# Output projection of two token mixers: one weight unit's matmuls for the second token tile moved behind the first tile's end

### Which function is being tuned?

```python
for i in range(DEPTH):
    hn = rmsnorm(h, mix_norm[i])
    h = h + hybrid_mixer(hn, w_in[i], ..., w_out[i], cos, sin)
    hn = rmsnorm(h, ffn_norm[i])
    if i % 2 == 0:
        h = h + swiglu(hn, dense_w_gate[j], dense_w_up[j], dense_w_down[j])
    else:
        h = h + moe_swiglu(hn, router[j], exp_w_gate[j], exp_w_up[j], exp_w_down[j])
return rmsnorm(h, final_norm)
```

### What does the change do?

`w_out`'s order becomes 12/0, 12/1, 13/0, 14/0, 15/0, 13/1, 14/1, 15/1. The wait for ScalarE's copy `t_cp`, which frees the banks of tile 1, comes ahead of 12/1 as before. `run(20)` becomes `run(18)`: the transposes of tile 0 stand two pieces sooner, and three pieces of 15/1 behind them. In `norm` of ScalarE, for i = 1 and 3, tile 0's hi parts come ahead of unit 17's hi split; in `norm` of VectorE, for i = 1, tile 0's lo parts come ahead of unit 17's lo split. Normalisation 2 keeps its order.

```diff
             def norm(i, next_unit):
 
                 squares(i, 0)
-                hi_unit(act, next_unit)
+                if i == 2:
+                    hi_unit(act, next_unit)
                 normed_hi(i, 0)
+                if i != 2:
+                    hi_unit(act, next_unit)
                 squares(i, 1)
                 normed_hi(i, 1)
...
                 scale(i, 0)
-                if i < 3:
+                if i == 2:
                     lo_unit(dve, next_unit)
                     normed_lo(i, 0)
+                    residual(i, 1, end)
+                elif i == 1:
+                    normed_lo(i, 0)
+                    lo_unit(dve, next_unit)
                     residual(i, 1, end)
                 else:
                     residual(i, 1, end)
...
                     yield from w_out(n0 + 12, 0, 0)
-                    yield from w_out(n0 + 13, 1, 0)
                     pe.wait_ge(t_cp, 2 * L + 1)
                     yield from w_out(n0 + 12, 0, 1)
-                    yield from w_out(n0 + 13, 1, 1)
+                    yield from w_out(n0 + 13, 1, 0)
                     pe.wait_ge(conv_lo, L + 1)
                     yield from w_out(n0 + 14, 2, 0)
                     pe.wait_ge(oT_lo, 2 * (L + 1))
                     yield from w_out(n0 + 15, 3, 0)
+                    yield from w_out(n0 + 13, 1, 1)
                     yield from w_out(n0 + 14, 2, 1)
                     yield from w_out(n0 + 15, 3, 1)
...
-                run(20)
+                run(18)
                 norm(2 * L + 1, 0)
                 whole(pieces)
```

### What does the profiler show before the change?

How to read it: one execution, slowest core, us unless ns; L and a number is a source line. 1 busy time by engine, 2 the same in 40 slices (tenths; PEclk the granted TensorE clock), 3 DMA queues, 4 the chain that set the end, 5 groups by cost and what they waited for, 6 DMA issues and landing times.

```text
span 1467.6 us, 18391 instructions
## 1 busy us (share of the span) xinstructions
PE 1418.3 (97%) x6914; PEld 1159.9 (79%) x6915; DVE 1147.7 (78%) x1072; ACT 941.3 (64%) x874; POOL 73.2 (5%) x60
## 2 busy tenths in 40 slices
PE   8999999999997899999999999999999999999996
PEld 5887888877875688888888888888888888888884
DVE  5756554556566698988888888888888888888996
ACT  4644434344633577777777777777777777777773
POOL 1130000001120000000000000000000000002000
PEclk9999999999998899999999999999999999999998
DMA  8434555542334499999999999999999999999991
GB/s 330 166 114 158 196 193 191 184 168 115 144 139 163 185 379 381 376 370 385 372 381 372 361 394 372 372 380 377 385 359 386 393 364 383 380 367 401 413 360 49
DMA packets 63232, 438.70 MB, mean 299 GB/s; under 512 B 7151, under 2 KB 7297, under 8 KB 11954
## 3 DMA queue, kind: packets, MB, share of 16 engines
q1 hardware_dynamic: 59042, 423.27, 75.2%
q0 software_dynamic: 4112, 14.35, 2.6%
HBM read 431.29 MB, written 6.29 MB: 298 GB/s over the span
## 4 chain that ended last, share of the span: by engine, by line
PE 90%; DVE 5%; ACT 2%; issue 2%; DMA 1%; SPq 0%; DVEq 0%; ACTq 0%
PE ps L1523 49%; PE ps L1547 24%; PE ps L1297 3%; PE ps L1399 3%; PE ps L1312 2%; PE ps L1539 2%; PE ps L1274 1%; DVE w_lo L309 1%; ACT w_hi L304 1%; PE ps L1286 1%; PE ps L1388 1%; DMA raw<-in_stream 1%; PE ps L1255 1%; DVE big L792 1%; PE ps L1637 0%
## 5 line engine op out<-in xcount | busy, mean ns | idle before, releaser
L309 DVE TENSOR_TENSOR w_lo<-raw,w_hi 128x2048 fp32r<-128x2048 f32 x400 | 920.3, 2301 | 209.1 <-ACT w_hi L304 198.4
L304 ACT ACTIVATE w_hi<-raw 128x2048 fp32r<-128x2048 f32 x400 | 764.7, 1913 | 130.0 <-PE ps L1547 97.9
L1523 PE MATMUL ps<-w_hi,xT_hi 128*128 128x512 f32 x1056 | 424.6, 402 | 2.2 <-DVE w_lo L309 1.7
L1523 PE MATMUL ps<-w_lo,xT_hi 128*128 128x512 f32 x1056 | 414.0, 392 | 0.0
L1523 PE MATMUL ps<-w_hi,xT_lo 128*128 128x512 f32 x1056 | 412.2, 390 | 0.0
L1523 PEld LDWEIGHTS ps<-w_lo,xT_hi 128*128 128x128 f32 x1056 | 198.5, 188 | 44.0
L1523 PEld LDWEIGHTS ps<-w_hi,xT_hi 128*128 128x128 f32 x1056 | 198.8, 188 | 40.5 <-DVE w_lo L309 1.9
L1523 PEld LDWEIGHTS ps<-w_hi,xT_lo 128*128 128x128 f32 x1056 | 199.4, 189 | 38.5
L1547 PE MATMUL ps<-w_hi,aT_hi 128*128 128x512 f32 x524 | 207.0, 395 | 0.0
L1547 PE MATMUL ps<-w_lo,aT_hi 128*128 128x512 f32 x524 | 204.2, 390 | 0.0
L1547 PE MATMUL ps<-w_hi,aT_lo 128*128 128x512 f32 x524 | 204.0, 389 | 0.0
(11 more groups left out here) (266 smaller groups left out, 1052.3 us busy)
## 6 DMA issues: line engine op xcount, KB each, us to landing
raw<-in_stream SPq DMA_DIRECT2D x400, 1024.0 KB, 6.8
outs<-work POOLq DMA_DIRECT2D x7, 512.0 KB, 7.5
gain<-in_gains POOLq DMA_DIRECT2D x4, 512.0 KB, 5.6
h<-in_x SPq DMA_DIRECT2D x2, 512.0 KB, 6.8
raw<-in_stream SPq DMA_DIRECT2D x2, 512.0 KB, 6.9
tokens<-big POOLq DMA_DIRECT2D x2, 512.0 KB, 2.9
out<-big SPq DMA_DIRECT2D x4, 256.0 KB, 2.0
cst<-in_consts SPq DMA_DIRECT2D x1, 581.0 KB, 11.1
```

Source lines behind the costliest of these rows:

```text
L304: nc.scalar.activation(w_hi[:, n % SPLIT, :], raw[:, n % RAW, :], ACT.Copy).then_inc(hi_done, 1)
L309: nc.vector.tensor_tensor(w_lo[:, n % SPLIT, :], raw[:, n % RAW, :], w_hi[:, n % SPLIT, :].bitcast(F32), ALU.subtract).then_inc(lo_done, 1)
L1523: last = nc.tensor.matmul(ps[:, 4 + s, :], (xT_hi, xT_lo)[xp][:, k, x * P:(x + 1) * P], w((n + half), wp, kk * 512, (kk + 1) * 512), start ...
```

### What were the times without the change?

| | |
|---|---|
| median of three runs | 1470.23 us (1469.21 to 1470.39) |
| the profiled execution | 1469.4 us |
| its span, first to last instruction | 1467.6 us |
| TensorE matmuls busy | 1418.3 us, 97% |
| VectorE / ScalarE busy | 1147.7 us, 78% / 941.3 us, 64% |
| mean granted TensorE clock | 0.987 of 2.4 GHz |
| all matmuls of line 1399 on the chain | 3% of the span |

### What did the forecast say?

TensorE, 90% of the last-ending chain, was taken to set the end. Delays of 7.2 us (mixer 0) and 7.8 us (mixer 1) took 1469.4 to 1484.4 us, plus 0.8 to the median: 1485.2 us, range 1481.5 to 1489.0.

### Did it help?

The kernel now needs 1.0% more time.

The median is 1484.34 us (1483.81 to 1486.51, five runs) beside 1470.39 us of the kernel before (five runs on the same chip): a ratio of 1.0102, interval 1.0091 to 1.0114, so 13.4 to 16.8 us more. The profiled execution took 1483.92 us. The forecast was 1485.2, range 1481.5 to 1489.0: slower, as forecast.

What follows compares the result with a forecast made beforehand.

Steps and rivals of the forecast that it cites:

- Tile 0 ends 2.75 us sooner, at no cost: Output projection: tile 0's last matmul moves from 131.65 to 128.90 us; unit 15's splits are ready in time.
- Unit 16 waits for unit 13, and tile 0's residual for unit 16: Late buffer holds unit 16's split, which holds tile 0's residual: 4.3 us late in mixer 0, 4.5 in mixer 1.
- the first rival: Unit 16's split not in the way: mixer 0's tile 1 residual 1.0 us late, mixer 1 nothing, 1471.3 us; chance 6%.
- TensorE's gaps: TensorE idles ahead of tile 0's transposes: 5.6 us in mixer 0, 5.8 us in mixer 1.
- Mixer 0, 7.2 us: Tile 1's residual in mixer 0 comes 7.2 us late, with bounds of 6.5 and 9.0 us.
- The clock's part: In mixer 0 the transposes take 0.65 us more, on the clock fallen in the gap.
- The upper bound: Mixer 0, 9.0 us: the clock falls once more in the gap before tile 1's transposes, losing 1.8 us.
- With the old `norm` 1.92 us less would be lost: Mixer 0: in the old order unit 17's hi split would lie in the wait for tile 0, saving 1.92 us.
- Mixer 1, 7.8 us: Tile 1's residual waits for TensorE's slow matmuls: 7.8 us late, between 5.9 at full clock and 8.5 slow throughout.
- Between the mixers nothing: Only the two mixers' delays, 7.2 and 7.8 us, enter the sum; no term stands between them.
- The sum: 7.2 + 7.8 = 15.0 us, added to the profiled execution's 1469.4 us, gives 1484.4 us.

Runs made afterwards that it cites:

- the second: Kernel before with only the new order of splits against tile 0's parts in `norm`, old matmul order: 1473.61 us, 1.0026.
- the fifth experiment: Changed kernel with 22 unread matmuls filling TensorE's gap ahead of tile 0's transposes in both mixers: 1482.99 us, 1.0096.
- The first experiment: Changed kernel with the old `norm` on both engines, keeping the new order of `w_out`'s matmuls: 1483.08 us, 1.0087.
- the third: Changed kernel with unit 16's hi split moved behind tile 0's squares and its lo split behind tile 0's scaling: 1471.19 us, 1.0006.
- fourth: Changed kernel, orders kept, with unit 16 split into two buffers of its own so it waits for no unit 13 matmul: 1471.24 us, 1.0007.
- seventh experiment: Kernel before with 49 unread matmuls in five TensorE waits between mixer 1's last matmul and the first expert: 1462.33 us, 0.9958.
- the sixth experiment: Changed kernel with the change kept only in mixer 0 and normalisation 1, mixer 1 as before: 1476.52 us, 1.0047.
- the eighth: Changed kernel with own buffers for unit 16, unit 17's splits put back, mixer 0's tile 1 residual between tile 0's lo halves: 1467.70 us, 0.9993.
- the ninth: The eighth plus the 49 unread matmuls of the seventh experiment and eight more at the dense part's end: 1460.06 us, 0.9940.

### Why was the prediction right, and where it was not?

- *Tile 0 ends 2.75 us sooner, at no cost.* Right: 131.65 became 128.75, 2.73 with the 0.17.
- *Unit 16 waits for unit 13, and tile 0's residual for unit 16.* Right, and shown by two experiments that take away one link each and land at 1471.2. That this is the first rival's number, 1471.3, is in part luck: its 1.0 us in mixer 0 was 0.35, and 1.6 us of slow clock, for which it had no term, made up for that. Predicted 4.3 and 4.5 us, measured 4.20 and 4.35. The trace agrees with the rule of the Trainium skill (TensorE: Matmul & The Clock Gate, the section on the array's architecture) that ScalarE and VectorE take their queues strictly in order: the residual had its input at 129.14 and started at 136.11, behind the split.
- *TensorE's gaps*: predicted 5.6 and 5.8 us, measured 5.51 and 5.65.
- *Mixer 0, 7.2 us*: measured 6.9. The clock's part, 0.65 us, is what the filled gap gave back. The upper bound, a second fall ahead of tile 1's transposes, did not happen: that wait was 1.57 us, and the transposes took 1.32. In the second to the fifth experiment that wait was 2.8 us, and there the clock fell; where the forecast put 1.8 us on it as a bound, it cost 1.2 to 1.6.
- *With the old `norm` 1.92 us less would be lost*: missed in size. The first experiment shows 1.4 in mixer 0: with unit 17's splits out of the way the residual of tile 1 meets TensorE's slow matmuls, a wait that I had not put under it.
- *Mixer 1, 7.8 us*: measured 7.3, mis-sized by 0.5. Tile 0's residual accounts for 0.15 of it; the rest is the clock, which was back after five slow matmuls, while I had left a part for a later return. The row that it was read from the earlier trace rows had given 7.6.
- *Between the mixers nothing*: missed by 0.4. Mixer 0's tile 1 was 6.74 late by the rows, mixer 1 began 6.35 late, for a reason of the clock (last section). And 0.5 came on top between tile 1's transposes, 13.68 late, and the first expert, 14.15 late (485.52 is now 499.67). Of this, 0.36 is the clock again: the router's matmuls come back to full pace 4.20 us after their first (479.81 to 484.01), 3.37 before (466.13 to 469.50), and what follows the product is 14.04 late; the last 0.1 comes where TensorE waits for the tokens' transfer (4.84 us, 4.76 before).
- *The sum*, 15.0 for the profiled execution: by the rows 6.74 - 0.39 + 7.31 + 0.49 = 14.15 up to the first expert, and the span grew by 14.4. The errors had both signs.

What is not settled: what decides how long the clock stays low behind one and the same wait, and why the median of five is 13.95 higher while the ratio stands for 15.0; both lie within its interval.

### What carries over to other kernels?

Before an order of work is changed so that something ends sooner, look at which buffer the moved work frees later, who writes to that buffer next, and what stands behind that writer on its engine. A split, copy or load that was always done in time shows as no wait in the profile until its buffer is late, and then what stands behind it on its engine is late too, as tile 0's residual was here. Waits of TensorE on a path that can't be shortened are worth filling with products that nobody reads: it gave 7 us here (1.6 of them in a slow stretch at the end that did not come), where the reordering, freed of its waits, gave 1.7 that can't be told from nothing. Look at the next wait too: filling only the one ahead of tile 0 let the clock fall at the one ahead of tile 1.

### What did the runs show of the hardware?

The same wait does not always lower the clock. At the end of the dense part TensorE waits 1.99 or 2.00 us in every kernel that leaves the wait as it is. In the kernel before, and in the third, fourth and seventh experiment, the transposes behind it ran slowly (1.77 to 1.87 us in place of 1.32); the next transposes of that kernel:

```profile
337.95 1.32 PE L1255 MATMUL ps<-cst,big 128*128 128x128 f32 x8 [0.61 <-DVE big L792]
```

In the changed kernel:

```profile
335.78 1.32 PE L1262 MATMUL ps<-cst,big 128*128 128x128 f32 x8 [1.99 <-DVE big L795]
...
337.56 0.63 PE L1554 MATMUL ps<-w_lo,end_aT_hi 128*128 128x512 f32 x1
337.98 0.63 PE L1554 MATMUL ps<-w_hi,end_aT_hi 128*128 128x512 f32 x1
...
344.37 1.32 PE L1262 MATMUL ps<-cst,big 128*128 128x128 f32 x8
```

Here the transposes run at full clock, and the matmuls stand 0.42 us apart only from 337.56 us on, 1.8 us after the wait was over. The next transposes come 8.59 us after the first ones, 8.90 before: 0.31 of the 0.39 us that mixer 0's delay lost on the way to mixer 1. In the sixth experiment, too, the transposes were at full clock and the matmuls behind them slow; in the first, the second, the fifth and the eighth the granted clock was 1.00 all through that stretch. The Trainium skill (TensorE: Matmul & The Clock Gate, the part on the clock gate) says that the point of change varies with where in a free-running count the first matmul lands; three outcomes behind one and the same wait would fit it, but what decided between them no run here shows.

The second place is the end of the program, behind a wait of 2.09 us in every kernel. In the kernel before:

```profile
1448.39 0.47 PE L1584 MATMUL ps<-w_hi,aT_hi 128*128 128x512 f32 x1 [2.09 <-DVE aT_lo L1017]
...
1449.62 0.63 PE L1584 MATMUL ps<-w_hi,aT_lo 128*128 128x512 f32 x1
1450.05 0.63 PE L1584 MATMUL ps<-w_lo,aT_hi 128*128 128x512 f32 x1
...
1454.53 0.50 PE L1595 MATMUL ps<-ys_hi,slotT 128*128 128x512 f32 x1 [0.65 <-DVE ys_lo L1205]
```

and in the seventh experiment:

```profile
1442.91 0.47 PE L1589 MATMUL ps<-w_hi,aT_hi 128*128 128x512 f32 x1 [2.09 <-DVE aT_lo L1017]
...
1447.46 0.50 PE L1600 MATMUL ps<-ys_hi,slotT 128*128 128x512 f32 x1 [0.16 <-DVE ys_lo L1205]
```

From the first matmul to the last group of matmuls it takes 6.14 us before, with matmuls 0.43 us apart, and 4.55 there. The changed kernel, the first six experiments and the eighth have 6.1 too, and the ninth, with the same filling, 4.56. That is worth 1.6 us at the end of the span, and it came unasked: the filling stands almost 1000 us ahead. What decided it no run here shows; that it is where the end falls against the clock is a guess. Executions of one kernel differ by as much: the third experiment's eleven go from 1468.82 us, at a mean granted clock of 0.988, to 1473.25, at 0.984. So a measured gain of a few tenths of a per cent can hold a part that the edit did not aim at.
